# The up weights of the later expert pairs, loaded through ScalarE's DMA queue instead of SyncE's

### Which function is being tuned?

```python
def hier_moe(h, w_rg, b_rg, w_re, b_re, w_eg, w_eu, w_ed):
    t = h.reshape(-1, d)
    ...
    gates = gates.astype(t.dtype)          # (256, 32): two experts of one group per token
    out = jnp.zeros_like(t)
    for e in range(N_EXPERTS):             # 32
        hid = jax.nn.silu(t @ w_eg[e]) * (t @ w_eu[e])   # gate, up: 1024 x 512
        out = out + gates[:, e:e + 1] * (hid @ w_ed[e])  # down: 512 x 1024
    return out.reshape(bsz, s, d)
```

### What does the change do?

The address of a gate or up unit is put into a function of its own, `gate_up_rows`. SP no longer issues the up units (n = 1, 3, 5, 7) of pairs 1 to 15, except unit 1 of pair 1; the even ones and the downs it still issues, in the same order and behind the same waits. ACT's `pair(i)` now issues the up units of pair i+1, through its own queue, with the same two waits ahead of each: units 1 and 5 ahead of the copy of the expert's products, units 3 and 7 right behind it. Pair 15 loads nothing, so ACT's loop is split in two. The further rounds are loaded by SP as before.

```diff
+        def gate_up_rows(n, expert):
+
+            wt = (a["w_eg"], a["w_eu"])[n % 2]
+            k0 = 4 * (n % 4 // 2)
+            return wt[0, bass.ds(expert, 1)].rearrange("o (p k) n -> p (o k) n", k=KC)[:, k0:k0 + 4, :]
...
-            for n in range(2, 8):
+            for n in (2, 4, 6):
                 sp.wait_ge(sig("m_used"), n + 1)
                 expert_unit(n, 2 + of_pair(n))
...
-            def gate_up_units(expert, used):
-
-                for n in range(8):
+            def gate_up_units(expert, used, units=range(8)):
+
+                for n in units:
                     sp.wait_ge(sig("m_used"), used + (n + 1))
                     sp.wait_ge(sig("x_loaded"), 16)
                     expert_unit(n, expert + of_pair(n))
...
             with sp.Fori(0, PAIRS // 2 - 3) as q:
                 for odd in range(2):
-                    gate_up_units(q * 4 + (12 + 2 * odd), q * (2 * PU) + (odd + 5) * PU)
+                    gate_up_units(q * 4 + (12 + 2 * odd), q * (2 * PU) + (odd + 5) * PU, range(0, 8, 2))
                     down_units(q * 4 + (12 + 2 * odd), odd, q * (2 * PU) + (odd + 4) * PU)
...
-            def pair(i):
+            def next_up_unit(n, i):
+
+                act.wait_ge(sig("m_used"), i * PU + (n + 1))
+                act.wait_ge(sig("x_loaded"), 16)
+                act.dma_start(mring[:, M_SLOT[n], :].rearrange("p (k n) -> p k n", k=4),
+                              gate_up_rows(n, (i + 1) * 2 + n // 4)).then_inc(sig(f"m_landed{n}"), 16)
+
+            def pair(i, loads=False):
 
                 for e in range(2):
+                    if loads and not (e == 0 and isinstance(i, int)):
+                        next_up_unit(4 * e + 1, i)
                     act.wait_ge(sig("m_used"), i * PU + (4 * e + 4))
                     act.activation(gu, pw[:, (2, 0)[e], :], ACT.Copy).then_inc(sig("gu_ready"), 1)
+                    if loads:
+                        next_up_unit(4 * e + 3, i)
                     if e == 1:
...
-            pair(0)
-            with act.Fori(0, nr * PAIRS + (PAIRS - 1)) as q:
-                pair(q + 1)
+            pair(0, loads=True)
+            with act.Fori(0, PAIRS - 2) as q:
+                pair(q + 1, loads=True)
+            with act.Fori(0, nr * PAIRS + 1) as q:
+                pair(q + (PAIRS - 1))
```

More of the change, by code:

```diff
@@ L328, in expert_unit @@
                 if n < 8:
-                    wt = (a["w_eg"], a["w_eu"])[n % 2]
-                    k0 = 4 * (n % 4 // 2)
-                    src = wt[0, bass.ds(x, 1)].rearrange("o (p k) n -> p (o k) n", k=KC)[:, k0:k0 + 4, :]
+                    src = gate_up_rows(n, x)
                 else:
@@ L387, in _ @@
                     down_units(q * 4 + (4 + 2 * odd), odd, q * (2 * PU) + odd * PU)
-                    gate_up_units(q * 4 + (4 + 2 * odd), q * (2 * PU) + (odd + 1) * PU)
+                    gate_up_units(q * 4 + (4 + 2 * odd), q * (2 * PU) + (odd + 1) * PU, range(0, 8, 2))
             with sp.Fori(0, PAIRS // 2 - 3) as q:
                 for odd in range(2):
-                    gate_up_units(q * 4 + (12 + 2 * odd), q * (2 * PU) + (odd + 5) * PU)
+                    gate_up_units(q * 4 + (12 + 2 * odd), q * (2 * PU) + (odd + 5) * PU, range(0, 8, 2))
                     down_units(q * 4 + (12 + 2 * odd), odd, q * (2 * PU) + (odd + 4) * PU)
```

### What did one profiled run look like?

The page is one execution under the profiler, slowest core; times in us unless marked ns, Lnnn a source line. Parts: engine busy times, 40 slices in busy tenths (PEclk is TensorE's granted clock), DMA queues, the critical chain, the costliest instruction groups (busy, mean ns, idle before and its releaser), DMA issues.

```text
span 1772.1 us, 24676 instructions
## 1 busy us (share of the span) xinstructions
PE 1745.0 (98%) x9801; PEld 1335.9 (75%) x9801; DVE 954.0 (54%) x1258; ACT 726.3 (41%) x1005; POOL 42.0 (2%) x57
## 2 busy tenths in 40 slices
PE   9999999999999999999999999999999999999998
PEld 8876454444445488888988888878888879888886
DVE  6684111111111286666787666676666864676665
ACT  5562111111111254345566434664346445553445
POOL 3000000000000000000000000000000001200000
PEclk9999999999999999999999999999999999999999
DMA  9277999999999955554435555365555544555551
GB/s 309 96 284 319 409 422 417 417 423 421 422 422 421 353 192 190 190 190 146 143 120 185 190 189 191 130 226 190 189 190 195 188 157 153 182 192 190 190 190 60
DMA packets 191241, 428.80 MB, mean 242 GB/s; under 512 B 7316, under 2 KB 145664, under 8 KB 166592
## 3 DMA queue, kind: packets, MB, share of 16 engines
q1 hardware_dynamic: 187952, 418.41, 64.3%
q0 software_dynamic: 3216, 9.37, 1.5%
HBM read 426.70 MB, written 1.05 MB: 241 GB/s over the span
## 4 chain that ended last, share of the span: by engine, by line
PE 89%; DVE 7%; ACT 3%; issue 1%; DVEq 0%; ACTq 0%
PE pw L538 65%; PE acc L538 23%; DVE wl L1953 1%; PE pw L928 1%; ACT arena L1716 1%; DVE x L2414 0%; ACT sm L1536 0%; DVE sm L2675 0%; DVE scr L2506 0%; DVE scr L2672 0%; ACT wh L1375 0%; PE pw L961 0%; PE pw L1303 0%; DVE scr L2688 0%; ACT arena L1694 0%
## 5 line engine op out<-in xcount | busy, mean ns | idle before, releaser
L538 PE MATMUL pw<-aa,wh 128*128 128x512 f32 (+1 forms) x2288 | 521.2, 354 | 1.9 <-DVE aa L1971 1.3
L1953 DVE TENSOR_TENSOR wl<-raw,wh 128x2048 fp32r<-128x2048 f32 x204 | 460.9, 2297 | 96.8 <-ACT wh L1375 94.2
L538 PEld LDWEIGHTS pw<-aa,wh 128*128 128x128 f32 x2288 | 395.9, 190 | 56.5 <-issue 3.5
L1375 ACT ACTIVATE wh<-raw 128x2048 fp32r<-128x2048 f32 x204 | 380.0, 1907 | 49.5 <-DMA raw<-in_odd_w_in 24.3
L538 PE MATMUL acc<-wh,aa 128*128 128x512 f32 x1088 | 346.9, 391 | 2.2 <-DVE aa L2511 1.9
L538 PE MATMUL pw<-mring,arena 128*64 128x512 f32 x1520 | 333.6, 594 | 0.7 <-issue 0.7
L538 PE MATMUL pw<-aa,wl 128*128 128x256 f32 x1880 | 324.8, 283 | 0.0
L538 PEld LDWEIGHTS pw<-aa,wl 128*128 128x128 f32 x1880 | 281.3, 191 | 14.0
L538 PEld LDWEIGHTS pw<-mring,arena 128*64 128x64 f32 x1520 | 106.5, 137 | 201.6 <-issue 199.4
L538 PEld LDWEIGHTS acc<-wh,aa 128*128 128x128 f32 x1088 | 204.4, 188 | 46.6 <-DVE aa L2511 3.6
L538 PE MATMUL acc<-wl,aa 128*128 128x512 f32 x544 | 212.3, 390 | 0.0
(11 more groups left out here) (436 smaller groups left out, 1267.8 us busy)
## 6 DMA issues: line engine op xcount, KB each, us to landing
raw<-in_ffn_w_in SPq DMA_DIRECT2D x88, 1024.0 KB, 5.0
mring<-in_w_ed SPq DMA_DIRECT2D x64, 1024.0 KB, 17.6
mring<-in_w_eg SPq DMA_DIRECT2D x63, 1024.0 KB, 13.1
mring<-in_w_eu SPq DMA_DIRECT2D x63, 1024.0 KB, 15.0
raw<-in_ffn_w_out SPq DMA_DIRECT2D x44, 1024.0 KB, 5.0
raw<-in_odd_w_in SPq DMA_DIRECT2D x24, 1024.0 KB, 5.3
raw<-in_w_in SPq DMA_DIRECT2D x12, 1024.0 KB, 9.8
raw<-in_even_w_in SPq DMA_DIRECT2D x11, 1024.0 KB, 5.2
```

Source lines behind the costliest of these rows:

```text
L538: return pe.matmul(out, lhs, rhs, start=start, stop=stop, skip_group_check=True)
L1375: act.activation(wh[:, u % RING, :], raw[:, u % RING, :], ACT.Copy).then_inc(sig(f"{ep}_hi"), 1)
L1953: dve.tensor_tensor(wl[:, u % RING, :], raw[:, u % RING, :], wh[:, u % RING, :].bitcast(F32), ALU.subtract).then_inc(sig(f"{ep}_lo"), 1)
```

### How long did it take before?

| | |
|---|---|
| time, median of 3 runs | 1771.89 us |
| lowest and highest | 1771.6 and 1776.62 us |
| profiled execution, its own time | 1774.16 us |
| its span, first to last instruction | 1772.1 us |
| PE busy over the span | 1745.0 us (98%) |
| ACT, DVE busy | 726.3 us (41%), 954.0 us (54%) |
| bytes moved by DMA | 428.80 MB |
| mean granted clock of TensorE | 0.996 |

### Did it help?

The kernel needs nearly the same time, 0.35% more.

| | before | after |
|---|---|---|
| median of 5 runs, us | 1774.29 | 1779.72 |
| lowest to highest, us | 1771.6 to 1776.62 | 1779.22 to 1781.99 |
| profiled execution, us (its span) | 1774.16 (1772.1) | 1779.22 (1777.2) |

The ratio of the times is 1.0035, with a 95% interval of 1.0025 to 1.0046. On 1774 us that is +6.2 us, between +4.4 and +8.2 (the two medians alone differ by 5.4). The forecast was +6.9.

What follows compares the result with a forecast made beforehand. The expert stage was taken as PE's until pair 15, with the transfer queue just behind. Passing up units delay the last down unit of pair 14: 1771.9 + 6.9 = 1778.8 us, 80% range 1771.5 to 1782.

Steps and rivals of the forecast that it cites:

- The ups pass: Expert stage: up units on ACT's queue pass SP's backlog, landing in about 7.3 us instead of 23 to 25; chance 0.66.
- Rival 1: Two weight queues: engines serve units in order of issue, nothing passes; 1771.9 to 1773.5 us; chance 0.20.
- The total doesn't grow or shrink: Expert stage transfers: with both queues at work the rate stays 421 GB/s.
- Rival 2: Expert stage transfers: two queues carry more, so at most PE's gap goes; 1771.0 us; chance 0.06.
- ACT's issues are hidden: ACT in each pair: four added issues of 0.55 us cost 0; the tightest, unit 7, has 1.35 us of cover.
- Rival 3: ACT held at unit 7's issue in four or five late pairs; about 1791 us at worst, 1784 with one third; chance 0.08.
- The last down unit of pair 14 lands when unit 3 of pair 15 did: End of expert stage: four up units pass it, 9.9 us of bytes, so it lands at 585.3.
- Place and size of the waits: PE, second half of the downs, pairs 10 or 11 to 14: about 1.6 us each, 7 to 8 in all.
- The sum: End of expert stage: +6.9 us; cross-check 9.9 less slack 2.3, less pair 15's existing 0.85 us gap, 6.8.
- The clock at value 0: PE behind waits of about 1.6 us: no clock loss taken, 1.7 us kept as upper bound.
- the landing of an up unit: ACT's queue: 2 x 2.49 us at half rate plus 2.3 us beside the bytes, about 7.3 us (6 to 9).
- the fourth up unit: Pair 15, ACT's queue: served 0.9 us before pair 14's last down unit lands; a whole unit less would make +4.4.

Runs made afterwards that it cites:

- e3: Kernel before, all on SP's queue, but pair 14's last down unit issued behind units 0 to 3 of pair 15: 1781.64 us, ratio 1.0048.
- e1: Against the kernel before, only the ups of pairs 1 to 9 (35 of 59 issues) go through ACT: 1775.27 us, ratio 1.0007.
- e7: Changed kernel with three gate units of pair 10 loaded only to 64 bytes a partition; against the kernel before 1772.59 us, ratio 0.9997.
- e2: Against the kernel before, only the ups of pair 15 (four issues) go through ACT: 1781.28 us, ratio 1.0051.
- e6: Kernel before with GpSimd's gain rows and constants of the second block (1 MB) held until pair 15's downs: 1773.68 us, ratio 1.0004.
- e5: Changed kernel with GpSimd's gain rows and constants (1 MB) held until pair 15's downs; against the kernel before 1781.36 us, ratio 1.0048.
- e4: Against the kernel before, the downs of pairs 6 to 15 go through ACT, gates and ups stay on SP: 1783.0 us, ratio 1.0052.

### Why was the prediction right, step by step?

- **The ups pass.** Shown: 10.4 us to landing, against 15.2. Rival 1 (order of arrival kept) is refuted. The Trainium skill (DMA: Bandwidth & Descriptors, "Queues, rings and completion order") says that the engines take turns between the queues that have work; the trace now agrees for SP's and ACT's queues. The four ups of pair 15 landed at 572.1, 577.1, 582.1 and 587.6, the first three 5.0 us apart: twice the 2.49 us of a unit.
- **The total doesn't grow or shrink.** Shown: 422 GB/s and a share of 1.01 in the pair, as before. Rival 2 is refuted. By 584.2 us, counted from 100 us on, both kernels had moved the same bytes: 194.20 MB before, 194.19 MB after. The Trainium skill (DMA: Bandwidth & Descriptors, "Issuing engines are not separate DMA queues") says that DMAs run on the same 16 engines and interleave, whoever issued them; the trace agrees, with 421 GB/s from one queue and 422 from two. e3 shows that the order of landing alone is worth some 8 us here, the clock that its long wait cost included.
- **ACT's issues are hidden.** Shown: 0.34 us each at the median (forecast 0.55), the waits of the copies unchanged; e1, e7. Rival 3 is refuted, and SP's long issues went away with the ups.
- **The last down unit of pair 14 lands when unit 3 of pair 15 did.** Forecast 585.3, measured 549.0 + 36.5 = 585.5.
- **Place and size of the waits.** Forecast pairs 10 or 11 to 14, 1.6 us each, 7 to 8 in all, none in pair 15; measured pairs 10 to 14, 1.04 to 1.68, 7.1 in all, none in pair 15. Not forecast: short waits of the weight loads for gates.
- **The sum.** The `y_hi` copy that ends the stage starts 7.2 us later (617.59 against 610.43); forecast 6.9. The interval of the measured +6.2 holds both. That the forecast of 1778.8 us lies within 1 us of the measured median of 1779.72 is partly luck: its base, 1771.89, became 1774.29 with two more runs (2.4 us more), and the rise between the medians came out 1.5 us smaller than forecast.
- **The clock at value 0.** Right for the five gaps: the 48 matmuls behind each take 10.52 us.

Two things were mis-sized. First, the landing of an up unit: forecast 7.3 us (6 to 9), measured 10.4, and 9.3 (8.7 to 9.5) for the 13 from 200 us on that were issued with no older unit open on ACT's queue. The 2.3 us taken beside the bytes came from an unloaded unit; next to a busy queue it is 9.3 - 5.0 = 4.3. Second, the fourth up unit was not served in time. The prediction counted it as if ACT's queue were empty, but the third was issued only 3.5 us ahead of it (572.92, 576.39) and landed at 582.1. The fourth landed at 587.6, 2.1 us behind the down unit, where the prediction had it 0.9 us ahead. At half rate some 1.05 us of its bytes came behind, so by the prediction's own count the down unit should have landed at 584.3. It landed 1.2 us later than that. The rate didn't take it, since the same bytes had moved by 584.2 us. A landing may need more time beside its bytes with two queues at work, as that of the up units did (4.3 us against 2.3); for the downs this wasn't tested, and the cause stays open. The two errors cancel in the sum, which is luck.

The span grew by 5.1 us only, less than the 7.2 at the end of the stage. The window behind PE's gap of 2.26 us at the end of the stage, in the kernel before and in the one after, shows one reason:

```profile
612.62:620.00 7.38, 7.38 (x25) 5.90 (x26) 4.93 (x11) 6.02 (x16) 0.00 (x0) 0.77 0.82 266
```

```profile
619.77:627.15 7.38, 7.38 (x32) 6.09 (x33) 5.30 (x12) 6.50 (x17) 0.00 (x0) 1.00 0.80 268
```

Same gap, same code behind it, and PE does 25 matmuls in one execution and 32 in the other. Behind a later gap (2.16 us before, 2.18 after) the granted clock differs in the same way, 0.79 over 8 us against 1.00. Each of the two is worth about 1.7 us (0.23 x 7.38, 0.21 x 8). The gap of 2.26 us stands in the profiles of all ten kernels; over the 7.38 us behind it the clock was 0.77 in four (before, e1, e2, e6) and 1.00 in six, with and without ACT's queue in either group. So some of the difference between two profiled executions is chance here. That the five runs of each kernel differ for the same reason was not measured.

### What carries over to other kernels?

Where the transfers and TensorE need nearly the same time, as here, a single queue in order of use is a schedule, and a second queue rewrites it: what went into it landed early, what stayed landed late, and the total stayed. The price is the bytes that pass, less the slack of the last unit that they pass (here 9.9 - 2.3 us, less the 0.85 us gap; long waits add clock to it), so only the end of the stream counts: e1 moved 35 units for nothing that could be measured, e2 moved four for 9 us, and in e7 7.5 us of slack given back took the whole price away. Before moving issues to another engine, look for the unit with the least slack and ask what will overtake it.

### What did the runs show of the hardware beyond that?

- Long waits cost clock as well. In e2 (gap of 3.53 us) and e3 (8.30 us) the granted clock fell to 0.50 inside the gap and stayed there for 6.8 and 10.3 us; 5.7 and 6.0 us of that were matmuls at half speed, a loss of 2.8 and 2.9 us. Behind the changed kernel's five gaps of 1.04 to 1.68 us it stayed at full speed. Between these it went either way: full after 1.80 (e5) and 1.83 (e4), lower after 2.01 and 2.27 (e4) and 2.13 (e5), and after the 2.26 at the end of the stage lower in four profiles of ten.
- SP's issues were long only with many units open. In the kernel before, all issues of expert units that took more than 1.1 us, up to 6.03, found ten or eleven older ones in SP's queue that had not landed (others that found as many took 0.33 us); in the changed kernel, where a third of the later units went to ACT, at most nine were open there and none took more than 1.10. ACT's issues took 0.34 to 0.40 us; in e2, one of its four took 1.97, with none of its own open.
